# GpSimd runs two slots ahead with the U gathers instead of one, in a two-layer encoder with a routed feed-forward

### What is the reference?

```python
def peer_ffn(h, w_q, sub_keys, u, v):          # 256 tokens, 8 heads, 16 experts for each head
    q = (x @ w_q).reshape(t, PEER_HEADS, 2, PEER_D_HALF)
    scores = jnp.einsum('thcd,cnd->thcn', q, sub_keys)
    ...                                        # top 16 of 128 twice, then top 16 of the 256 pairs
    idx = jnp.take_along_axis(cand_i, pos, axis=-1)
    g = jax.nn.softmax(best_s, axis=-1)
    ...
    def one_block(args):                       # 128 tokens, 8 * 16 = 128 chosen experts each
        u_sel = u[i_blk]                       # rows of 2048 floats, 16384 rows in each table
        a = gelu(einsum('tkd,td->tk', u_sel, x_blk)) * g_blk
        return einsum('tk,tkd->td', a, v[i_blk])
```

### What does the change do?

The loop that issues the gathers has U of slot n+1 in front of V of slot n; now it has U of slot n+2 there, and two U gathers ahead of the loop instead of one. The rings, the waits of each gather and the programs of the other engines are as before.

```diff
-LEAD = 1
+LEAD = 2
```

### What did one profiled run look like?

How to read it: one execution, slowest core, us unless ns; L and a number is a source line. 1 busy time by engine, 2 the same in 40 slices (tenths; PEclk the granted TensorE clock), 3 DMA queues, 4 the chain that set the end, 5 groups by cost and what they waited for, 6 DMA issues and landing times.

```text
span 3722.3 us, 26806 instructions
## 1 busy us (share of the span) xinstructions
PE 2952.7 (79%) x7322; PEld 1394.0 (37%) x7322; DVE 2019.5 (54%) x3600; ACT 967.0 (26%) x2387; POOL 1474.6 (40%) x1065
## 2 busy tenths in 40 slices
PE   7888967777777887888878788898797876777776
PEld 6445733333332433433333234344343332222222
DVE  2333166666667543544554654364356566767775
ACT  3334322222122232332221222242232122222221
POOL 4002555555465322222332533232234355555553
PEclk8777998999888998989998899899899998888888
DMA  4212499999999999999999999999999999999998
GB/s 140 78 59 97 160 395 416 416 416 415 416 403 420 407 356 350 407 353 365 403 414 410 417 412 365 350 407 370 350 410 414 410 374 422 421 422 421 421 420 354
DMA packets 295622, 1345.36 MB, mean 361 GB/s; under 512 B 27200, under 2 KB 48192, under 8 KB 163136
## 3 DMA queue, kind: packets, MB, share of 16 engines
q0 software_dynamic: 147456, 1073.81, 69.9%
q1 hardware_dynamic: 148032, 269.99, 22.3%
HBM read 1341.62 MB, written 2.10 MB: 361 GB/s over the span
## 4 chain that ended last, share of the span: by engine, by line
DMA 54%; PE 24%; issue 14%; DVE 3%; POOL 3%; ACT 1%; SPq 0%; DVEq 0%; POOLq 0%; ACTq 0%
DMA room<-in_peer_v_dram,index 29%; DMA wbuf<-in_fox_w_in_dram 19%; PE psum L959 10%; PE psum L1008 9%; DMA wbuf<-in_fox_w_o_dram 4%; POOL room L650 2%; PE psum L722 1%; PE psum L724 1%; PE psum L723 1%; POOL room L660 1%; DMA room<-in_peer_u_dram,index 1%; DMA wbuf<-in_peer_w_q_dram 1%; DVE resid L1946 0%; DVE room L1935 0%; DVE normed L1966 0%
## 5 line engine op out<-in xcount | busy, mean ns | idle before, releaser
L959 PE MATMUL psum<-room,diag 128*128 128x512 f32 x3072 | 1610.9, 666 | 457.7 <-DMA room<-in_peer_v_dram,index 401.0
L1935 DVE CUSTOM_DVE_ANT_0 room<-room,normed 128x2048 f32<-128x2048 f32 x512 | 1172.5, 2290 | 447.2 <-DMA room<-in_peer_u_dram,index 441.2
L660 POOL DMA_INDIRECT room<-in_peer_v_dram,index x512 | 752.3, 1469 | 1293.6 <-PE psum L959 1235.1
L959 PEld LDWEIGHTS psum<-room,diag 128*128 128x128 f32 x3072 | 615.1, 209 | 1384.2 <-issue 1274.0
L1008 PE MATMUL psum<-wbuf,normedT 128*128 128x512 f32 x1536 | 807.0, 674 | 232.4 <-DMA wbuf<-in_fox_w_in_dram 165.3
L650 POOL DMA_INDIRECT room<-in_peer_u_dram,index x512 | 606.2, 1184 | 618.8 <-DVE dots L1935 339.0
L1008 PEld LDWEIGHTS psum<-wbuf,normedT 128*128 128x128 f32 x1536 | 320.1, 217 | 635.4 <-issue 425.0
L1946 DVE SCALAR_TENSOR_TENSOR resid<-room,acts,resid 128x512 f32<-128x512 f32 x512 | 384.0, 750 | 278.4 <-issue 188.3
L1368 ACT ACTIVATE acts<-dots 128x1 f32<-128x1 f32 x512 | 103.2, 202 | 1578.0 <-DVE dots L1935 1577.5
L634 POOL TENSOR_TENSOR w_low<-wbuf,w_high 128x2048 fp32r<-128x2048 f32 (+1 forms) x28 | 113.9, 4079 | 311.9 <-ACT w_high L1223 311.9
L1377 ACT ACTIVATE diag<-ident,acts 128x128 f32<-128x128 f32 x512 | 205.6, 401 | 49.7 <-ACT acts L1372 3.4
(11 more groups left out here) (197 smaller groups left out, 1808.3 us busy)
## 6 DMA issues: line engine op xcount, KB each, us to landing
wbuf<-in_fox_w_in_dram SPq DMA_DIRECT2D x128, 1024.0 KB, 29.1
wbuf<-in_fox_w_o_dram SPq DMA_DIRECT2D x32, 1024.0 KB, 24.3
wbuf<-in_peer_w_q_dram SPq DMA_DIRECT2D x32, 1024.0 KB, 29.6
wbuf<-in_mla_w_o_dram SPq DMA_DIRECT2D x16, 1024.0 KB, 5.2
wbuf<-in_peer_w_q_dram SPq DMA_DIRECT2D x32, 512.0 KB, 17.5
wbuf<-in_mla_w_in_dram SPq DMA_DIRECT2D x8, 1024.0 KB, 8.2
wbuf<-in_mla_w_kvb_dram SPq DMA_DIRECT2D x32, 256.0 KB, 3.4
room<-in_peer_u_dram,index POOLq DMA_INDIRECT x512, 16.2
```

Of the source, the lines that this page charges most:

```text
L660: pool.indirect_dma_start(v_ring[:, r, :], None, v_table, bass.IndirectOffsetOnAxis(index[:, number % 2, s:s + 1], 0)).then_inc(v_full[r], 16)
L959: mm = pe.matmul(psum[:, q, :], diag[:, r, :], v_ring[:, r, q * TILE:(q + 1) * TILE], start=at == 0, stop=at == WINDOW - 1, skip_group_che ...
L1935: V.tensor_tensor_reduce(u_ring[:, r, :], u_ring[:, r, :], normed[:, b, :], 1.0, 0.0, ALU.mult, ALU.add, dots[:, r:r + 1]).then_inc(dot_do ...
```

### What were the times without the change?

| | |
|---|---|
| time, median of 3 runs | 3722.24 us (3722.0 to 3728.72) |
| the profiled execution: time, span | 3724.14 us, 3722.3 us |
| busy: PE, DVE, POOL, ACT | 2952.7, 2019.5, 1474.6, 967.0 us |
| DMA moved | 1345.36 MB, mean 361 GB/s |
| U gathers (L650): issued from, to | 469.5 us to 3690.3 us |

### Did it help?

Change in run time: +0.17%.

With U two slots ahead the kernel takes 3728.31 us (median of 20 runs, 3721.41 to 3736.95), the kernel before 3721.81 us (20 runs, 3712.6 to 3728.72). The ratio is 1.0017, 95% interval 1.0011 to 1.0024: 6.5 us slower. The loss is less than the spread of single runs, and the one profiled execution after is a short one (span 3719.2 us), so its whole span says nothing; what counts in it is how single stretches look.

The account below looks back on a forecast made before the run. The prediction took the DMA engines to bound the kernel from the first gather on. With 0 us from the steady slots and a few us either way elsewhere, it forecast 3720 us, range 3702 to 3738.

Parts of the forecast that it names:

- The DMA engines bound the kernel from the first gather on: Whole kernel after the first gather: two queues fill 92.2% of 3722.3 us, 3432 us; the change removes no bytes.
- The wait that the lead can shorten, TensorE's for the diagonal, is off the path: TensorE's 47.9 us in 22 waits could shrink, but is worth nothing while the transfers never pause.
- VectorE's order eats the extra lead, and the queue gets shallower by about one gather: VectorE's axpy of the slot before precedes the next dot, eating most extra lead; queue about one gather shallower.
- Shallower, but not empty, so 0 us from the steady slots: Steady slots: the queue never empties, DMA share 1.01 with or without the choice filling VectorE, so 0 us.
- Slower, if GpSimd holds V behind U and the queue runs dry for 2.3 us in each unit: 73 us: GpSimd's V waits behind a later U; 2.3 us dry in each of 32 units, 73 us, 3795 us; slower 0.17.
- the head, the borders of windows and the mix of transfers: Kernel head, window borders, and the gather and weight mix in windows 1 and 2: a few us either way.

### Why the prediction of no change was wrong

The main cause is a late dot that now holds up a V gather too. A slot is one U gather and one V gather of 128 rows each, 16 slots are a unit, 128 a window, and the choice is VectorE's work, in three slots of each unit, that picks the rows of the next. A U buffer comes free with VectorE's dot of its rows; a V buffer is used by VectorE's axpy, which adds part of its rows to the output, and by TensorE. GpSimd issues all gathers in one order. With U two slots ahead, the U gather in front of each V gather is that of one slot later and needs a dot one slot later, and the V gather that used to stand ahead of that U gather now stands behind it. When VectorE is held up, by the choice above all, the dot is late, and V waits with U. At one choice of the last window V of slot 446 left at 3378.24 us in place of 3372.04, with no wait of its own, and was used 8.0 us after its issue where it had been 15.9. In the 5 us that began 13 us behind the end of the choice, the transfers ran at 352 GB/s in place of 424.

That late dots make these holes, and not the swapped order as such, is shown by the length of the choice: with it 4.4 us longer in each unit, U two ahead took 3792.84 us and U one ahead 3734.56, a difference of 58.3 us in place of 6.5. And with the choice left out, 96 slots of the last window took the same with either lead (480.06 us two ahead, 480.30 one ahead), where with it they took 484.82 and 481.93. How much of the whole 6.5 us these holes make is known only in part; the end of this section says how far.

The Trainium skill's page "DMA: Bandwidth & Descriptors", section "Anatomy of one DMA — SWDGE (gpsimd) path", says that "DMA engines do not wait on semaphores": a wait is done on the issuing engine, ahead of dispatch. By that, one held gather holds all that its engine issues after it; the trace agrees, with a V gather that began 0.30 us behind the end of the U gather that had waited 4.77 us.

Point by point:

- *The DMA engines bound the kernel from the first gather on.* Right: in the slices of the page the share stays at 9 tenths or more, and the bytes are the same. But a full average only says that there is no hole yet.
- *The wait that the lead can shorten, TensorE's for the diagonal, is off the path.* Right: it fell from 47.9 to 26.8 us, and the kernel became no faster.
- *VectorE's order eats the extra lead, and the queue gets shallower by about one gather.* Right, with its size: the median time from issue to landing of a U gather fell from 16.2 to 13.8 us, 2.4 us, and one gather takes 2.5 us of the DMA engines (half a slot of 5.0). With VectorE's axpy put one slot later, so that the dots come sooner, the last window was back at 421 to 422 GB/s with the same lead (412 to 415 without that), and the 96 slots took 482.40 us.
- *Shallower, but not empty, so 0 us from the steady slots.* This step failed. It set the mean depth against the mean slot. The slots without a choice cost nothing indeed (480.06 us against 480.30), but the depth that counts is the one behind the longest stall. There, V was 8.0 us old when used, and the shortest time from issue to landing of any V gather after the change was 7.0 us: little was queued. The prediction took a stretch in which the choice keeps VectorE busy for 9.75 of 10 us, at a DMA share of 1.01, as proof that a stall does no harm. That stretch lies ahead of the hole, and it came from a kernel with 8 us more in reserve (15.9 less 8.0). In the last window the term put at 0 measured 0.48 us for each choice (484.82 less 481.93 us, over six).
- *Slower, if GpSimd holds V behind U and the queue runs dry for 2.3 us in each unit: 73 us.* This was the mechanism, with a size far too large: a choice of the last window cost 0.48 us, since the queue ran thin and not dry. With the choice 4.4 us longer it ran dry (a share of 0.48 in the 5 us behind one choice), and a choice cost 4.4 us there.
- *The time, 3720 us, in a range of 3702 to 3738.* Measured 3728.31, against 3721.81 before in the same runs: 0.17% slower. The time lies in the range, but by luck: the range was given for the head, the borders of windows and the mix of transfers, and what is shown of the loss came from the slots that were put at 0.

What stays open: the last window accounts for about 3.4 us of the 6.5 (seven choices of 0.48 us), or for 2.0 us if its ends are counted in (643.74 us against 641.70, from the last axpy of the window before). One choice of the first window, its seventh, has such a hole too, deeper than before. The 40 us around it, before and then after (engines' busy time, clock, DMA share, GB/s):

```profile
1050.00:1090.00 40.00, 27.02 (x56) 10.65 (x54) 31.64 (x61) 10.30 (x28) 21.74 (x15) 0.87 0.95 377
```

```profile
1050.00:1090.00 40.00, 25.05 (x43) 9.68 (x44) 31.71 (x61) 10.25 (x29) 23.00 (x16) 0.87 0.89 341
```

That is 1.4 MB less, or 3.4 us at 420 GB/s, and the first window as a whole took 2.2 us longer (683.87 us against 681.64, first axpy to last). Why this choice and not the six ahead of it was not tried, and with VectorE's axpy one slot later the first window still took 683.42 us. These are single executions; in windows 1 and 2, with dense work between the slots, units of single executions differ by up to some 10 us either way, so that no cost can be placed there. Without the choice the medians were 3713.44 us (one ahead) and 3717.33 us (two ahead), in intervals that overlap; whether some cost is left there that isn't the choice's, such as VectorE's waits for TensorE in windows 1 and 2, these runs don't decide.

### What carries over to other kernels?

Two streams of transfers issued by one engine in program order share their waits: moving one stream ahead makes the other wait for what the first needs. Before a lead is made longer with rings of the same size, look up which event each issue then waits for, and how late that event comes in the worst slot, not in the mean one. A queue that is always full in the profile says nothing of its reserve; the time from issue to landing behind the longest stall, set against the shortest such time in the trace, does. One slot more of lead cost 6.5 us here, the next one 72 us more (3804.9 us, against 3726.01 before in the same runs).

### What did the runs show of the hardware that was not expected?

A gather that GpSimd issues while VectorE takes a dot is held until the dot has ended: 186 of the 188 such gathers in the trace after ended about 0.8 us behind their dot. VectorE's dots after the change, behind the choice:

```profile
3374.84 2.28 DVE L1935 CUSTOM_DVE_ANT_0 room<-room,normed 128x2048 f32<-128x2048 f32 x1
...
3377.71 2.29 DVE L1935 CUSTOM_DVE_ANT_0 room<-room,normed 128x2048 f32<-128x2048 f32 x1
...
3381.93 2.29 DVE L1935 CUSTOM_DVE_ANT_0 room<-room,normed 128x2048 f32<-128x2048 f32 x1
```

The gathers issued at 3375.03, 3378.24 and 3382.36 us took 2.90, 2.57 and 2.66 us, and each ended 0.80 to 0.81 us behind the end of its dot; one that met neither a dot nor an axpy mostly took 0.94 us (an axpy holds a gather in the same way, 170 of 173). The Trainium skill's page "SBUF — State Buffer", section "SBUF: two separate sides", has a shared pair of ports that VectorE and GpSimd take as an exclusive lock, with two inputs in SBUF on VectorE's side and a read of SBUF on GpSimd's as one of the cases; these numbers agree with it (dot and axpy read two inputs in SBUF, the gather its row numbers). So dots that catch up back to back slow the gathers that are to refill the queue: behind the choice GpSimd issued without a wait from 3378.24 to 3397.16 us, 3.8 us for a pair, not much faster than the 5.0 us in which the DMA engines moved one. What share of the loss this has was not tried.
